# Loading a transformer block's first weights for two heads at a time, and spreading projection work more evenly over the heads

**Trace summary.** One profiled execution on the slowest core, in us unless ns is written; L12 is line 12 of the kernel. 1 busy time (PEld: TensorE's weight loads), 2 busy tenths in 40 slices (PEclk: granted clock), 3 DMA queues, 4 the chain that ended last, 5 costly groups with the idle time before them and its releaser, 6 DMA issues.

```text
span 1215.3 us, 27259 instructions; the slowest of 8 cores (1206.4 to 1215.3 us)
## 1 busy us (share of the span) xinstructions
PE 1150.9 (95%) x10098; PEld 679.2 (56%) x10098; DVE 570.2 (47%) x1022; ACT 646.3 (53%) x917; POOL 188.7 (16%) x268
## 2 busy tenths in 40 slices
PE   2699999999999999999999879999999999999997
PEld 1477567657567667658677434445554444444443
DVE  3586332532633533433556679723476222233377
ACT  3563688788688788787665523633323111111153
POOL 2000320420421321323213400100000010101000
PEclk9799999999999999999999999999999999999999
DMA  9954400000400000000200742432353050715024
GB/s 245 263 168 79 53 2 2 2 2 2 54 2 2 2 2 2 1 2 4 35 2 3 84 56 36 61 44 36 101 108 53 1 70 1 185 24 70 1 104 173
DMA packets 69390, 64.90 MB, mean 53 GB/s; under 512 B 5904, under 2 KB 58640, under 8 KB 69264
## 3 DMA queue, kind: packets, MB, share of 16 engines
q0 software_dynamic: 52000, 25.43, 16.4%
q1 hardware_dynamic: 17264, 37.73, 9.6%
HBM read 80.19 MB, written 8.39 MB: 73 GB/s over the span
## 4 chain that ended last, share of the span: by engine, by line
PE 87%; DVE 5%; DMA 4%; issue 2%; SPq 1%; ACT 0%; POOL 0%; DVEq 0%; ACTq 0%; POOLq 0%
PE psall L839 30%; PE psall L780 14%; PE psall L737 13%; PE psall L743 9%; PE psall L761 9%; PE psall L856 5%; PE psall L907 5%; DMA sb_wqkv<-w_in 3%; PE psall L716 1%; DMA sb_V<-w_in 1%; SPq L582 1%; DVE sb_o_n L1127 1%; DVE sb_fo L1102 1%; DVE sb_fin L1129 1%; PE psall L693 1%
## 5 line engine op out<-in xcount | busy, mean ns | idle before, releaser
L980 ACT ACTIVATE sb_P<-psall,sb_bias 128x1024 bf16<-128x1024 f32 (+2 forms) x480 | 434.7, 967 | 145.5 <-PE psall L761 145.4
L839 PE MATMUL psall<-sb_hT_own,sb_wh 128*128 128x512 bf16 x1160 | 268.6, 379 | 0.0
L780 PE MATMUL psall<-sb_V,sb_P 128*128 128x129 bf16 x3192 | 221.8, 220 | 11.3 <-DVE sb_fo L1102 8.2
L780 PEld LDWEIGHTS psall<-sb_V,sb_P 128*128 128x128 bf16 x3192 | 195.0, 98 | 52.0 <-issue 22.8
L671 POOL TENSOR_TENSOR sb_P<-sb_P,sb_trim 128x256 bf16<-128x256 bf16 x208 | 140.6, 701 | 417.6 <-ACT sb_P L980 417.2
L839 PEld LDWEIGHTS psall<-sb_hT_own,sb_wh 128*128 128x128 bf16 x1160 | 111.5, 98 | 125.8
L1012 ACT ACTIVATE sb_tA<-psall 128x512 bf16<-128x512 f32 x96 | 57.3, 597 | 219.4 <-PE psall L839 219.3
L761 PE MATMUL psall<-sb_QT,sb_KT 64*128 64x512 bf16 (+3 forms) x1272 | 135.4, 301 | 4.8 <-ACT sb_P L980 2.7
L737 PE MATMUL psall<-sb_hT_own,sb_wqkv 128*128 128x512 bf16 x512 | 129.7, 391 | 1.3 <-DVE sb_KT L1084 1.3
L1087 DVE CAST sb_V<-psall 128x512 bf16<-128x512 f32 x59 | 40.7, 690 | 141.9 <-PE psall L743 141.6
L761 PEld LDWEIGHTS psall<-sb_QT,sb_KT 64*128 64x128 bf16 x1272 | 49.7, 94 | 51.9 <-issue 24.8
(11 more groups left out here) (131 smaller groups left out, 1014.6 us busy)
## 6 DMA issues: line engine op xcount, KB each, us to landing
sb_o_n<-x SPq DMA_DIRECT2D x34, 512.0 KB, 10.6
sb_wh<-w_in POOLq DMA_DIRECT2D x24, 512.0 KB, 11.8
sb_wqkv<-w_in POOLq DMA_DIRECT2D x11, 512.0 KB, 7.7
sb_YA<-x SPq DMA_DIRECT2D x8, 512.0 KB, 9.3
out<-sb_o_n SPq DMA_DIRECT2D x16, 256.0 KB, 2.1
out<-sb_YA SPq DMA_DIRECT2D x16, 256.0 KB, 2.1
sb_fo<-x SPq DMA_DIRECT2D x6, 512.0 KB, 12.8
sb_wh<-w_a POOLq DMA_DIRECT2D x4, 512.0 KB, 6.7
```

The costliest lines, as they stand in the source:

```text
L780: mm = e.matmul(reg, lhsT=P[n % NP][:, m, a:a + 128], rhs=V[p % 3][:, NOWN * which + j, 0:VW], start=first, stop=False, skip_group_check=True)
L839: mm = e.matmul(bank(b), lhsT=wt[:, dc, c4 * 128:(c4 + 1) * 128], rhs=srcT[:, dc, tg * 512:(tg + 1) * 512], start=(dc == 0), stop=(dc == 7))
L980: ex = e.activation(out=P[n % NP][:, :, a:b], in_=S[:, :, a:b], func=AF.Exp, scale=0.125, bias=bias[:, col:col + 1])
```

**Old kernel.**

- median of 3 runs: 1219.56 us (1218.49 to 1220.71)
- profiled execution: 1216.44 us, span 1215.3 us on the slowest core
- TensorE (PE) busy: 1150.9 us, 95%
- ScalarE (ACT) busy: 646.3 us, 53%
- VectorE (DVE) busy: 570.2 us, 47%
- opening stage, 0 to 60 us: PE busy 2.19, 12.54 and 12.57 us in three stretches of 20 us, DMA share 0.82, 1.06 and 1.02
- heavy heads, 200 to 300 us: PE busy 98.98 us, ACT 80.59 us
- light heads, 640 to 720 us: PE busy 18.72, 18.33, 16.20 and 13.59 us in four stretches of 20 us

**Reference program.**

```python
# x: (4, 4096, 1024) float32; 8 heads, head dim 2 x 64, value dim 128
h = rms_norm(x)
q, k, v, z_a, u, vb, z_b, g_a, g_b = split(h @ w_in)          # each 1024 wide
for each head: p1 = softmax(q1 k1^T/8 - slope*dist), p2 likewise   # causal
               o = (p1 - lam * p2) @ v
y_a = rms_norm(o) * (1 - lam_init) * silu(z_a)
y_b = gelu(u) * (W_s @ layer_norm(gelu(vb)) + b) * silu(z_b)       # chunks of 128
x = x + (sigmoid(g_a) * (y_a @ w_a) + sigmoid(g_b) * (y_b @ w_b)) @ w_out
out = rms_norm(x)
```

**Patch.** The first two heads' weights were loaded in two ways: head 0 in float32 by SyncE between the loads of x, then copied to bf16 by GpSimd, and head 1 by a casting load on GpSimd's queue, both in rows of 512 B. Now GpSimd's queue loads both heads at once, in rows of 1 KB: K at the start, Q after block 1 of x has landed, V after block 3. The order of the units now takes both heads group by group, where head 1 followed head 0 by one group. The quanta per pass are shared out anew, 1080 in all as before. The weights of the last two heads are issued one pass later, and the wait for bank 7's last copy moves from ahead of the gate stage to the first use of bank 7 in it.

```diff
-ALLOT = [160, 160, 160, 160, 150, 114, 100, 76]
+ALLOT = [145, 145, 145, 145, 150, 130, 120, 100]
...
 def first_units():
-    def of(p, i):
-        kinds = (i, 8 + i, 12 + i) if i < 4 else (i, 12 + i)
-        return [(p, u) for u in kinds]
-
-    out = of(0, 0)
-    for i in range(1, 8):
-        out += of(0, i) + of(1, i - 1)
-    return out + of(1, 7)
+    out = []
+    for i in range(8):
+        for p in range(2):
+            out += [(p, u) for u in ((i, 8 + i, 12 + i) if i < 4 else (i, 12 + i))]
+    return out
...
                 e.dma_start(out=xt[t % NX], in_=x_d[t * 128:(t + 1) * 128, :]).then_inc(s_x[t % NX], 16)
-                if t in (2, 4, 6):
-                    i = t // 2 - 1
-                    c0 = (C_K, C_Q, C_V)[i] + HEADS[0] * 128
-                    e.dma_start(out=wf[i], in_=w_in_d[:, c0:c0 + 128].rearrange("(dc p) c -> p dc c", p=128)
-                                ).then_inc(s_wf[i], 16)
...
+            def head_weights(pp, i):
+                hp = HEADS[2 * pp] // 2
+                wt, c0 = ((wK, C_K), (wQ, C_Q), (wV, C_V))[i]
+                e.dma_start(out=wt[pp % 2][:], in_=w_in_d[:, c0 + hp * 256:c0 + (hp + 1) * 256].rearrange(
+                    "(dc p) c -> p dc c", p=128)).then_inc(s_wqkv[pp % 2][i], 16)
+
             def pair_weights(pp):
-                hp = HEADS[2 * pp] // 2
-                for wt, c0, s_w in ((wK, C_K, 0), (wQ, C_Q, 1), (wV, C_V, 2)):
-                    e.dma_start(out=wt[pp % 2][:], in_=w_in_d[:, c0 + hp * 256:c0 + (hp + 1) * 256].rearrange(
-                        "(dc p) c -> p dc c", p=128)).then_inc(s_wqkv[pp % 2][s_w], 16)
+                for i in range(3):
+                    head_weights(pp, i)
...
+            head_weights(0, 0)
             v_ones(0)
             v_ones(1)
-            for i, (wt, c0) in enumerate(((wK, C_K), (wQ, C_Q), (wV, C_V))):
-                w0 = HEADS[0] % 2 * 128
-                e.wait_ge(s_wf[i], 16)
-                e.tensor_copy(out=wt[0][:, :, w0:w0 + 128], in_=wf[i]).then_inc(s_wc, 1)
-                w0 = HEADS[1] % 2 * 128
-                e.dma_start(out=wt[0][:, :, w0:w0 + 128],
-                            in_=w_in_d[:, c0 + HEADS[1] * 128:c0 + HEADS[1] * 128 + 128].rearrange(
-                                "(dc p) c -> p dc c", p=128)).then_inc(s_second[i], 16)
+            e.wait_ge(s_x[1], 16)
+            head_weights(0, 1)
+            e.wait_ge(s_x[3], 16)
+            head_weights(0, 2)
...
-                if n == FIRST[p] and p == 2:
+                if n == FIRST[p] and p == 3:
                     e.wait_ge(s_proj, NPROJ * 4)
                     pair_weights(3)
...
                 if q == 0 and u in (0, 8, 12):
                     i = {0: 0, 8: 1, 12: 2}[u]
-                    if p == 0:
-                        e.wait_ge(s_wc, i + 1)
-                    elif p == 1:
-                        e.wait_ge(s_second[i], 16)
-                    elif p % 2 == 0:
-                        e.wait_ge(s_wqkv[wi][i], 16 * (p // 4 + wi))
+                    if p % 2 == 0:
+                        e.wait_ge(s_wqkv[wi][i], 16 * (p // 4 + 1))
...
                 elif 4 <= b < 7:
                     e.wait_ge(s_oc[b - 4], 4 * NH)
+                elif b == 7:
+                    e.wait_ge(s_pev, evicted(NH, NZ - 1))
                 return b
...
             e.wait_ge(s_exp, NSTEPS)
-            e.wait_ge(s_pev, evicted(NH, NZ - 1))
-
             e.wait_ge(s_wsb, 1)
```

More of the change, by code:

```diff
@@ L394, in build_nc @@
             xs = [P[i][:].rearrange("p m n -> p (m n)") for i in range(NXS)]
-            third = [KT[2][:].bitcast(F32)[:, 0:D], KT[2][:].bitcast(F32)[:, D:2 * D],
-                     V[2][:].rearrange("p b e -> p (b e)").bitcast(F32)[:, 0:D]]
-            wf = [x.rearrange("p (k c) -> p k c", k=8) for x in third]
             gbc = V[2][:].rearrange("p b e -> p (b e)").bitcast(F32)[:, D:2 * D]
@@ L431, in build_nc @@
         s_wz = semaphore("s_wz")
-        s_wf = [semaphore("s_wf%s" % c) for c in "kqv"]
-        s_wc = semaphore("s_wc")
-        s_second = [semaphore("s_second%s" % c) for c in "kqv"]
         s_wh = [semaphore("s_wh%d" % i) for i in range(NWB)]
@@ L648, in pool_program @@
             e.wait_ge(s_xs, NB)
-            e.wait_ge(s_wc, 3)
             v_ones(2)
```

**Forecast.** The prediction took the opening to be bound first by DMA, then by TensorE. Gains of 5 us (opening), 4 us (light heads) and 3 us (bank 7 wait) sum to 12 us, giving 1208 us, range 1199 to 1216.

**Outcome.** Change in run time: +0.98%.

The changed kernel takes 1231.49 us (1231.08 to 1231.77) against 1219.49 us for the kernel before: 12.0 us more, ratio 1.0098 (95% interval 1.008 to 1.0115, which is 10 to 14 us). The forecast was 1208 us.

What follows compares the result with a forecast made beforehand.

Steps and rivals of the forecast that it cites:

- The opening: Opening stage, up to the last unit before the attention passes: ends at 120 us against 125, so 5 us gained.
- sum for V's landing: Opening: three weight loads from about 3 us land V near 43 us, taken as 41 since x is held back.
- 13.3 us a load: Opening, GpSimd's queue: time for each weight load of 1024 rows beside the x loads.
- strongest rival: Opening: x takes more DMA, V lands near 55 us, opening ends at 134, about 1223 us; only slower overall given, 0.06.
- What came behind V: Opening after V lands: 38 units at 2.02 us are 77 us, plus some 2 us for a fallen clock.
- The light heads: Light heads' passes: the 60 quanta moved there give TensorE work in most of its waits, 4 us gained.
- The heavy heads: Heavy heads' passes: ScalarE 80% busy between 200 and 300 us, so 15 quanta (3 us) fewer per head open no wait.
- The wait for bank 7's last copy: Before line 849: the 3.1 us wait goes, as bank 7 is first needed two projections later; 3 us gained.

**Why the prediction was wrong.**

The forecast was 12 us faster; the kernel became 12 us slower. Two parts of the change cost time. One is the new share of quanta (matmuls of later heads' projections, put between a pass's own) over the eight attention passes: with the old share put back and all else as changed, the kernel takes 1222.3 us instead of 1231.5, 9.2 us less. The other is the new opening: with the old opening put back, it takes 1226.1 us, 5.4 us less. Averaged over the cores the passes start 7.4 us later (123.3 to 130.7 us), and from there to the end of the vb projections, the first stage behind the passes, the new share costs 8.3 us (649.0 to 657.3).

- **The opening: 5 us of gain were forecast, 7.4 of loss came.** The forecast had seen that the third unit in TensorE's order waits for the last of three weight loads (K, Q, V), and that these share the DMA engines with x. The step that failed is its sum for V's landing: 41 us, built from a start near 3 us, 13.3 us a load, and 2 us off because x would be held back while TensorE stands. On the mean core V landed at 48.7 us. The price of a load held: Q and V came 12.8 and 14.1 us behind the load before them. The first load did not fit: it was issued at 1.6 us, GpSimd's queue moved its first packets only after 5.5 us, and it landed at 21.8 us where the sum has 16.3. And x was not held back in time: right up to 45 us the two queues move equal numbers of packets (739 and 736 from 35 to 45 us). Both were in view: in the kernel before, the first of the three loads that gave the 13.3 us had taken 16.9 us from its issue, and the forecast's own strongest rival had V at 55 us. (That rival's time does not follow from its steps: an opening that ends at 134 us, 9 us late, with nothing left of the other gains makes about 1229 us, not 1223.)
- **What came behind V was nearly right**: 79 us were forecast, 2 of them for a clock that falls in the wait; 81.8 were measured. On the slowest core TensorE had waited 9.5 us, its granted clock was 0.67 and 0.70 of full speed from 40 to 50 and from 50 to 60 us, which mixes its two levels (1.2 and 2.4 GHz), and 24 V matmuls took 2.72 us at 51 us where they take 1.50 us at 66 us.
- **That the shared queues are the cause is shown**: with the loads of x held back from block 8 on until V had landed, GpSimd's queue moved 1589 packets in 5 us instead of 361, V landed at 31.2 us on the slowest core, the passes started at 117.8 us and the kernel took 1218.3 us. The opening is then 5.5 us shorter than before the change (123.3 to 117.8). How much of that is due to the 1 KB rows and the new order of the units is not shown, as no run holds x back in the kernel before. Nor was x held back together with the old share; if the two gains add up, that kernel would take about 1209 us (an estimate: 1231.5 less 13.2 and 9.2).
- **The light heads: 4 us of gain were forecast; their new shares cost 5.0** (1231.5 us against 1226.5 with the heavy heads still cut and the light passes as before). The waits for the emptied sums did fall, from 8.0 to 2.6 us, more than forecast. The failed step is that extra quanta only fill idle time. They pass through a single bank that VectorE must empty in its own order. The last pass has 8 pairs of steps; with 100 quanta, 12.5 a pair at 8 a unit, unit follows unit, and a unit's copy stands behind VectorE's finish of a group of outputs: the waits of the z_a gate's units, the last of the filler, rose from 2.3 to 10.4 us. With 76 quanta in the last pass and the 24 in the two before it, these fell to 3.2 us, but the waits for the sums rose to 5.3 and the kernel still took 1229.4 us.
- **The heavy heads: "15 quanta fewer should open no wait" was wrong.** ScalarE is 80% busy there on average, but TensorE's waits for its exponentials and for GpSimd's masks went from 4.1 to 9.0 us over the run, some 3.5 us of the rise in the four heavy passes. The second to fourth of these got 1 to 2 us shorter for 3.2 us of matmuls taken out. With the cut alone, the 60 quanta given to the fifth pass, the kernel took 1226.5 us against 1222.3 with the old share.
- **The wait for bank 7's last copy, moved from ahead of the gate stage to the bank's first use in it: 3 us of gain were forecast, none is seen.** TensorE no longer waits 3.1 us ahead of the gate stage, but 6 vb units later it waits 3.3 us for bank 0, which VectorE empties only after it has finished the last group and the norm of all heads (at 743 to 745 us). VectorE's chain ended last, not bank 7's copy.
- **The later weights had no price in the forecast and seem to give 3 us**: with the weights of the last two heads issued one pass later, the third pass took 91.8 us instead of 95.0 with the same 160 quanta, means of the cores. Without that the loss would have been larger.

**What to carry to other kernels.**

A small load on a second queue is not a small delay: where two queues take turns packet by packet, as these did, count the packets of the small load and charge each with one packet of the big one, add the time from the issue to the queue's first packet, and check what the first engine in order does until the last load lands. Work put into a pass as filler needs a buffer emptied by another engine; ask whose order that emptying stands in before counting the filler as free. An average busy share of 80% does not say that no step waits: cutting the filler there by 9% opened about 4 us of waits.

**What the runs showed of the hardware that was not expected.**

GpSimd's weight queue moved 361 packets of 512 B in 5 us beside x and 1589 alone. The change halves the number of weight rows over both queues, but a load on GpSimd's queue has 1024 rows as before, with twice the bytes in each. Beside x that made little difference: with rows of 256 B (in bf16) the second and third load landed 12.2 and 13.4 us after the one before in the kernel before, with rows of 512 B 12.8 and 14.1 us after it in the changed one (means of the cores). It is consistent with rows, not bytes, setting the time while the queue is shared; the two kernels' other traffic differs. The first load on this queue moved its first packets 4 us or more after its issue, in both kernels (issue at 1.6 us, first packets after 5.5 us on all cores of the changed one; issue at 16.5 us, first packets after 21 us on the slowest core of the one before).
